# Mixture-of-experts rows: gathered from a plain store by token lists, instead of scattered into expert slots first

## The edit

The normed rows are now also stored in plain order, to `xt_rows`, while the phase ahead of the routing makes them. The routing block compares each row's rank with the numbers 0 to 63 (`mine`) and multiplies the result, on TensorE, with the row's number in the column of its expert (`tokens`): each expert pair's list of row numbers comes out in PSUM. A gather takes a pair's rows from `xt_rows` by this list, the first one still within the routing block. The sums for the ranks are fewer and wider matmuls. What places the extra rows moves into the expert block, and the scatters there (10 in layer 0, 8 in layer 1, as before) skip each row that has a place in the first 64 slots. They run behind the gathers of pairs 0 and 1; pair 2 waits for them, since its buffer is a tile that they read. One gather fewer than before is issued ahead. The 16 zero fills of the part of `xs_rows` that is no longer read are gone.

```diff
+        xt = nc.dram_tensor("xt_rows", [T, D], F32).ap()
...
+        def store_rows(sp, order):
+
+            for i, t in enumerate(order):
+                sp.wait_ge(s_xn, i + 1)
+                sp.dma_start(xt[P * t:P * t + rows_of(t), :], xn[0:rows_of(t), t, :]).then_inc(s_xt, 16)
...
         def clear_slots(eng):

-            slots = [buf[n:n + P, :] for buf in (xs, ys) for n in range(0, SLOTS, P)]
+            slots = [xs[n:n + P, :] for n in range(NE * CAP, SLOTS, P)] + [ys[n:n + P, :] for n in range(0, SLOTS, P)]
...
                     prefetch(sp)
+                    store_rows(sp, ORDER)
...
+        def own_places(dve):
...
+            count = first[:, GROUPS + EXPERTS:]
+            dve.wait_ge(s_router, 16 * len(router_loads))
+            do(dve.tensor_copy(ranks[:, 0:NE], count))
...
+                do(dve.tensor_scalar(numbers[:, k * NT:(k + 1) * NT], count[:, 0:NT], float(P), own_row, ALU.mult, ALU.add))
+
...
-            with ExitStack() as route:
-                route_phase(L, f"m{L}_", moe_sems, scope_alloc(route), gate, posi, xe, tiles, bank,
-                            lambda sp: ring.fill(sp, range(EARLY, RING)))
-            expert_phase(L, moe_sems, ring, tiles)
+            with ExitStack() as inner:
+                al = scope_alloc(inner)
+                xgT = al(f"m{L}_xgT", [P, 2, KC, P])
+                fresh = al(f"m{L}_x_fresh", [P, XBUF - 1, D])
+                xg = [*(fresh[:, b, :] for b in range(XBUF - 1)), xn[:, 0, :]]
+                s_x = moe_sems(*(f"x_{b}" for b in range(XBUF)))
+                tail = route_phase(L, f"m{L}_", moe_sems, al, gate, xe, tiles, bank, lambda sp: ring.fill(sp, range(EARLY, RING)),
+                                   xgT[:, :, :, :].rearrange("p a c n -> p (a c n)"), fresh, xg, s_x)
+                expert_phase(L, moe_sems, al, ring, tiles, xgT, xg, s_x, tail)
+
+        def gather(pool, p, xg, s_x):
+            pool.indirect_dma_start(xg[p % XBUF], None, xt[:, :], bass.IndirectOffsetOnAxis(idx[:, p:p + 1], 0),
+                                    bounds_check=T - 1, oob_is_err=False).then_inc(s_x[p % XBUF], 16)
...
+            mine = fresh[:, 1, 0:lists[0]].rearrange("p (k n) -> p k n", n=CAP)
+            tokens = fresh[:, 1, lists[0]:lists[1]].rearrange("p (k n) -> p k n", n=NE)
...
                 @block.tensor
                 def _(pe):
                     pe.wait_ge(s_M, 1)
-                    for t in range(NT):
-                        for k in range(t):
-                            pe.matmul(ps[:, 5, t * NE:(t + 1) * NE], ones[:, :], M[:, k, :], start=k == 0, stop=False)
-                        pe.matmul(ps[:, 5, t * NE:(t + 1) * NE], later[:, :], M[:, t, :], start=t == 0, stop=True)
+                    cum, chosen = ps[:, 5, 0:NT * NE], M[:, :, :].rearrange("p t e -> p (t e)")
+                    pe.matmul(cum, later[:, :], chosen, start=True, stop=False)
+                    for k in range(1, NT):
+                        last = pe.matmul(cum[:, k * NE:], ones[:, :], chosen[:, 0:(NT - k) * NE], start=False, stop=k == NT - 1)
+                    last.then_inc(s_cum, 1)
                     for k in range(NT):
                         last = pe.matmul(ps[0:NE, 6, 0:1], M[:, k, :], ones[:, 0:1], start=k == 0, stop=k == NT - 1)
-                    last.then_inc(s_cum, 1)
+                    last.then_inc(s_nt, 1)
+                    pe.wait_ge(s_mine, 1)
+                    used = [k * NT + t for k in range(2) for t in range(tiles)]
+                    for n in used:
+                        by_pair = tokens[:, n, :].rearrange("p (a b) -> p b a", b=2)
+                        for half in range(2):
+                            last = pe.matmul(ps[CAP * half:CAP * half + CAP, LIST_BANK, 0:PAIRS], mine[:, n, :], by_pair[:, half, :],
+                                             start=n == used[0], stop=n == used[-1])
+                    last.then_inc(s_list, 1)
                     for k in range(NT):
                         pe.matmul(ps[:, COUNT_BANK, 0:NE], ones[:, :], M[:, k, :], start=k == 0, stop=k == NT - 1)
-                    pe.matmul(ps[:, COUNT_BANK, NE:NE + 1], later[:, :], ones[:, 0:1], start=True, stop=True)
-                    pe.wait_ge(s_nt, 1)
-                    pe.matmul(ps[:, 7, 0:NE], ntb[:, :], expert_tab[:, 0:NE], start=True, stop=True)
-                    pe.matmul(ps[0:NE, 7, 64:65], expert_tab[:, 0:NE], nt[:, :], start=True, stop=True).then_inc(s_base, 1)
-                    pe.wait_ge(s_ind, 1)
-                    pe.matmul(ps[0:1, 6, 0:1], ones[0:NE, 0:1], nt[:, :], start=True, stop=True)
-                    pe.matmul(ps[0:1, 6, 1:NX + 1], expert_tab[:, NE:NE + 1], ind2[:, :], start=True, stop=True).then_inc(s_xe, 1)
+
+                @block.gpsimd
+                def _(pool):
+                    pool.memset(fresh[:, 0, :], 0.0).then_inc(s_fresh, 1)
+                    pool.memset(fresh[:, 1, lists[1]:], 0.0).then_inc(s_fresh, 1)
+                    pool.wait_ge(s_fresh, 2)
+                    pool.wait_ge(s_xt, stored_rows)
+                    pool.wait_ge(s_idx, 1)
+                    gather(pool, 0, xg, s_x)
...
+                    flat_k = lambda ap: ap.rearrange("p k t e -> p (k t) e")
+                    do(dve.tensor_tensor(tokens, flat_k(OH[:, :, :, :]), numbers.unsqueeze(2).to_broadcast([P, 2 * NT, NE]), ALU.mult))
                     dve.wait_ge(s_cum, 1)
-                    both(dve.tensor_scalar(cnt[:, :], ps[0:NE, 6, 0:1], 1.0 / CAP, -1.0, ALU.mult, ALU.add),
-                         dve.tensor_tensor(pr[:, :, :, :], OH[:, :, :, :], two(ps[:, 5, 0:NT * NE].rearrange("p (a b) -> p a b", a=NT)),
-                                           ALU.mult))
+                    tt(pr[:, :, :, :], OH[:, :, :, :], two(ps[:, 5, 0:NT * NE].rearrange("p (a b) -> p a b", a=NT)), ALU.mult)
+                    reduce(num(RK), pr[:, :, :, :], ALU.add)
+                    rank_of = pair_[:, RK, :, :].rearrange("p k t -> p (k t)").unsqueeze(2).to_broadcast([P, 2 * NT, CAP])
+                    dve.tensor_tensor(mine, rank_of, ranks.unsqueeze(1).to_broadcast([P, 2 * NT, CAP]), ALU.is_equal).then_inc(s_mine, 1)
+                    dve.wait_ge(s_nt, 1)
...
+                    dve.wait_ge(s_list, 1)
+                    dve.tensor_scalar(idx[:, :], ps[:, LIST_BANK, 0:PAIRS], float(FAR), None, ALU.add).then_inc(s_idx, 1)
+                    dve.wait_ge(s_idx, 1)
...
+            def bases(pe):
+
+                pe.matmul(ps[:, BASE_BANK, 0:NE], ntb[:, :], expert_tab[:, 0:NE], start=True, stop=True)
+                pe.matmul(ps[0:NE, BASE_BANK, 64:65], expert_tab[:, 0:NE], nt[:, :], start=True, stop=True).then_inc(s_base, 1)
+
+            def extras(pe):
+
+                pe.wait_ge(s_ind, 1)
+                pe.matmul(ps[0:1, BASE_BANK, 0:1], ones[0:NE, 0:1], nt[:, :], start=True, stop=True)
+                pe.matmul(ps[0:1, BASE_BANK, 1:NX + 1], expert_tab[:, NE:NE + 1], ind2[:, :], start=True, stop=True).then_inc(s_extra, 1)
...
+            def places(dve):
...
+                both(dve.scalar_tensor_tensor(out=num(X), in0=num(BASE), scalar=float(-CAP), in1=num(EX), op0=ALU.mult, op1=ALU.add),
+                     dve.scalar_tensor_tensor(out=num(Z), in0=num(BASE), scalar=float(CAP), in1=num(RK), op0=ALU.mult, op1=ALU.add))
+                do(dve.tensor_tensor(num(X), num(X), num(LT), ALU.mult))
+                do(dve.tensor_tensor(num(X), num(X), num(Z), ALU.add))
+                both(dve.tensor_copy(posi[:, :, :], num(X)),
+                     dve.tensor_scalar(num(Z), num(X), float(NE * CAP), ABSENT, ALU.is_lt, ALU.mult))
+                dve.tensor_tensor(posx[:, :, :], num(X), num(Z), ALU.add).then_inc(s_posx, 1)
...
-                        def gather(p):
-                            if p >= XBUF:
-                                pool.wait_ge(s_tx, p - XBUF + 1)
-                            pool.indirect_dma_start(xg[:, p % XBUF, :], None, xs[:, :], bass.IndirectOffsetOnAxis(idx[:, p:p + 1], 0),
-                                                    bounds_check=SLOTS - 1, oob_is_err=False).then_inc(s_x[p % XBUF], 16)
-
+                        for p in range(1, XBUF - 1):
+                            gather(pool, p, xg, s_x)
+                        pool.wait_ge(s_posx, 1)
                         if L == 0:
-                            pool.wait_ge(s_clear, 16 * 2 * (SLOTS // P))
-                        for t in range(tiles):
+                            pool.wait_ge(s_clear, 16 * (SLOTS + NX * CAP) // P)
+                        for t in reversed(range(tiles)):
                             for k in range(2):
                                 r = rows_of(t)
-                                pool.indirect_dma_start(xs[:, :], bass.IndirectOffsetOnAxis(posi[0:r, k, t:t + 1], 0),
-                                                        xn[0:r, t, :], None).then_inc(s_sc, 16)
-                        pool.wait_ge(s_rows, 2)
```

(149 more changed lines are left out.)

10 lines of the change are left out of this document (5 added, 5 removed).

## The computation

```python
def hierarchical_moe(y, w_group, b_group, w_router, b_router, w1, w3, w2):
    xt = y.reshape(B * T, D)
    g_prob = softmax(xt @ w_group + b_group)
    p_group, g_idx = lax.top_k(g_prob, 1)
    e_logits = (xt @ w_router + b_router)[chosen group]
    e_val, e_idx = lax.top_k(e_logits, MOE_TOPK)          # 2 of 8
    e_w = jax.nn.softmax(e_val, axis=-1) * p_group
    ...
    for g in range(MOE_GROUPS):
        a = jnp.einsum('nd,edf->nef', xt, w1[g])
        b = jnp.einsum('nd,edf->nef', xt, w3[g])
        hid = jax.nn.silu(a) * b * gate[:, g, :, None]
        out = out + jnp.einsum('nef,efd->nd', hid, w2[g])
    return out

h = h + mixer(rmsnorm(h, norm_mix[layer]))
h = h + hierarchical_moe(rmsnorm(h, norm_ffn[layer]), ...)
```

## Baseline

| | us |
|---|---|
| median of 3 runs | 1510.11 (1505.88 to 1513.07) |
| the profiled execution | 1516.1, span 1514.2 |
| PE busy | 1230.3 (81%) |
| DVE, ACT, POOL busy | 558.3, 271.8, 196.6 |

### One profiled run, no edit

The page is one execution under the profiler, slowest core; times in us unless marked ns, Lnnn a source line. Parts: engine busy times, 40 slices in busy tenths (PEclk is TensorE's granted clock), DMA queues, the critical chain, the costliest instruction groups (busy, mean ns, idle before and its releaser), DMA issues. The chain is left out here.

```text
span 1514.2 us, 16121 instructions
## 1 busy us (share of the span) xinstructions
PE 1230.3 (81%) x6374; PEld 787.6 (52%) x6374; DVE 558.3 (37%) x1064; ACT 271.8 (18%) x510; POOL 196.6 (13%) x249
## 2 busy tenths in 40 slices
PE   6999898799559987863999969899897379988870
PEld 5785565445435554533788724444545345555540
DVE  2301476532402211117389952744522312211114
ACT  3001544411011111002122222011021011101101
POOL 1110121100032221112000020010000222211112
PEclk9999899899669999995999979999998589999996
DMA  8200159961469999946324000000470669999975
GB/s 263 92 15 1 17 160 323 308 279 73 173 227 410 417 418 418 418 196 220 94 70 149 9 0 0 0 0 1 157 305 0 263 250 418 418 416 418 415 248 188
DMA packets 72119, 312.31 MB, mean 206 GB/s; under 512 B 27528, under 2 KB 28040, under 8 KB 45352
## 3 DMA queue, kind: packets, MB, share of 16 engines
q1 hardware_dynamic: 57256, 276.80, 47.5%
q0 software_dynamic: 14464, 33.89, 6.2%
q10 hardware_dynamic: 320, 0.52, 0.1%
HBM read 299.97 MB, written 53.08 MB: 233 GB/s over the span
## 5 line engine op out<-in xcount | busy, mean ns | idle before, releaser
L594 PE MATMUL ps<-m_w,m_xgT 128*64 128x256 f32 x1056 | 251.1, 393 | 46.9 <-DMA m_w<-in_moe_w 41.7
L595 PE MATMUL ps<-m_w,m_xgT 128*64 128x256 f32 x1056 | 251.9, 394 | 0.0
L594 PEld LDWEIGHTS ps<-m_w,m_xgT 128*64 128x64 f32 x1056 | 147.0, 142 | 143.7 <-issue 83.0
L1662 PE MATMUL ps<-yT_c,c_w 128*128 128x264 f32 x640 | 147.0, 394 | 0.6 <-PEq L827 0.6
L595 PEld LDWEIGHTS ps<-m_w,m_xgT 128*64 128x64 f32 x1056 | 147.0, 142 | 0.0
L612 PE MATMUL ps<-m_w,m_hT 128*64 128x512 f32 x264 | 126.3, 601 | 16.9 <-issue 15.5
L1662 PEld LDWEIGHTS ps<-yT_c,c_w 128*128 128x128 f32 x640 | 124.0, 194 | 23.2 <-issue 1.5
L613 PE MATMUL ps<-m_w,m_hT 128*64 128x512 f32 x264 | 127.4, 605 | 0.0
L671 POOL DMA_INDIRECT ys_rows<-rows,m_y_rows x64 | 63.7, 995 | 368.4 <-DVE rows L642 363.1
L638 DVE COPY m_hT<-ps 128x128 f32<-128x128 f32 x66 | 19.2, 291 | 246.7 <-PE ps L604 246.7
L625 ACT ACTIVATE m_sg<-ps 64x256 f32<-64x256 f32 x66 | 24.8, 376 | 386.0 <-PE ps L595 386.0
(11 more groups left out here) (324 smaller groups left out, 1701.3 us busy)
## 6 DMA issues: line engine op xcount, KB each, us to landing
m_w<-in_moe_w SPq DMA_DIRECT2D x198, 1024.0 KB, 25.8
xs_rows<-in_zeros SPq DMA_DIRECT2D x24, 512.0 KB, 16.1
ys_rows<-in_zeros SPq DMA_DIRECT2D x24, 512.0 KB, 40.0
c_w<-in_wc SPq DMA_DIRECT2D x20, 512.0 KB, 3.6
a_w<-in_wa SPq DMA_DIRECT2D x13, 512.0 KB, 5.6
qkT<-in_a_w_out SPq DMA_DIRECT2D x8, 512.0 KB, 50.0
wo_c<-in_c_w_out SPq DMA_DIRECT2D x8, 512.0 KB, 6.7
h<-in_x SPq DMA_DIRECT2D x4, 512.0 KB, 7.6
```

Source lines behind the costliest of these rows:

```text
L594: pe.matmul(ps[C, bank, 0:HID], x[:, c, :], w1[r][:, c, :], start=c == 0, stop=c == KC - 1)
L595: last = pe.matmul(ps[UP, bank, 0:HID], x[:, c, :], w3[r][:, c, :], start=c == 0, stop=c == KC - 1)
L1662: last = pe.matmul(ps[:, 2 * s + n, 0:HT], wr[:, j % R, c, :], yT[:, c, n * HT:(n + 1) * HT], start=c == 0, stop=c == KC - 1)
```

## Measured

New time over old: 0.9854, so faster.

| | before | after |
|---|---|---|
| median of 4 runs, us | 1511.59 | 1489.84 |
| lowest to highest, us | 1505.88 to 1513.33 | 1489.03 to 1494.32 |
| ratio to before | | 0.9854, 95% interval 0.9814 to 0.9895 |
| span of the profiled execution, us | 1514.2 | 1487.1 |

The change makes the kernel 1.5% faster, about 22 us. The forecast was 1474 us, so some 16 us of the expected gain are missing.

The account below looks back on a forecast made before the run. The prediction took the weight stream to bound each expert block, restarting once the first expert's products free a place. From 1510 us it took 40 saved at the two block heads and added 4 coming back: 1474 us, range 1463 to 1489.

Parts of the forecast that it names:

- What bounds the expert blocks: In each expert block: the weight stream at 410 to 418 GB/s; time saved before the first rows reach TensorE counts fully.
- the ring: Places for loaded expert weights: six experts wait at block start; loading resumes when the first expert's products free a place.
- the sum: Whole kernel: 1510 us before, less 40 saved over both layers, plus 4 that come back, gives 1474 us.
- How much earlier the first pair comes: First rank sum to first transposes: 14.8 us instead of 34.6 in layer 0, 13.7 instead of 33.7 in layer 1.
- The 20 list products: Routing block, layer 0: products making the row lists, put at 0.28 us each, about 6 us.
- What comes back: Expert blocks: third pair, gathered after all scatters, lands under the full weight stream; 2 us lost per layer.
- The strongest way to no gain: Both layers: third pair's gather lands 20 us late, TensorE and stream stall, time 1512 us; chance of the same 0.04.
- The total: Whole kernel: 1474 us forecast, 1463 to 1489, with a chance of 0.94 that it is faster.
- Side effects: Row stores in plain order and dropped zero fills: claimed to lie off the path, with no term in the forecast.

## Review

### Why the prediction missed

**The main cause.** The change lets TensorE begin the expert work about 20 us earlier in each of the two expert blocks, and then makes it wait 7.4 us, in each, for the third pair of rows, whose gather stands behind all the scatters of extra rows. With that gather moved ahead of the scatters (and two scatters of one row tile left out) the kernel ran at 0.9762 of the time before, with it behind the scatters of that row tile and ahead of the other six at 0.9775, against 0.9854 for the change as made: the wait holds some 12 to 14 us of 1512. The forecast had allowed 4 us for it. With the first three gathers put back behind the scatters and all else of the change kept, the ratio was 0.9985, with an interval of 0.9965 to 1.0005: the earlier gathers are the gain, but for some 5 us at most.

**What bounds the expert blocks: right, but not one for one.** The prediction said that the weight stream does, at 410 to 418 GB/s, that it starts again only when the first expert frees a place in the ring, and that time won ahead of that therefore comes out of the total one for one. Without the wait for the third pair, the stretch from the first rank sum to the combine block became 19.5 and 17.0 us shorter than before, for first transposes 21.3 and 19.6 us earlier. So some 2 us per layer, which the sum put at nothing, are lost on the way. With the first three gathers behind the scatters, 7.0 us won at the two heads gave 2.5, so the loss does not hang on gathering early. No experiment isolates it, and its cause stays open.

**How much earlier the first pair comes: right in sum, because two errors cancel.** Forecast was 14.8 us from the first rank sum to the first transposes in layer 0, measured were 13.3; in layer 1 13.7 and 14.0. The 20 list products were put at 0.28 us each, 6 us, from products with 128 columns of weights that took 0.47 us each. They took 2.33 us together, 0.12 us each. Against that, 3.5 us were allowed for the gather, and it took 6.3: it was issued 1.0 us after its indices were ready, landed 4.2 us later, and the transposes began 1.1 us behind the landing, with other products of the expert block ahead of them. That the sum came out is luck.

**What comes back: the step that failed.** The prediction saw that the third pair would be gathered only after all the scatters, some 16 us into the block, and land under the full weight stream, and allowed 2 us per layer. The place was right and the size was not. The gather was issued at 428.67 us and took 8.6 us to land; TensorE was ready near 429.9, and waited 7.4 us. The weight stream lost 5.9 us by it in layer 0, and the stage 6.3 us (5.4 in layer 1). Most of the rows to size it with were there. In the kernel before, the transposes of the third pair stood 20.4 us behind those of the first (433.17 to 453.56), and that is when TensorE would ask for it:

```profile
453.56 1.16 PE L586 MATMUL ps<-ident,rows 128*128 128x128 f32 x8
```

The scatters and the wait for them took 15.6 us. The prediction took its landing times, a median of 8.5 us and up to 29.4, from all transfers of the slot buffer, zero fills and scatters among them; the 32 gathers alone took 3.4 to 10.5 us, with a median of 8.6, and 29.4 us was a plain load of an extra tile. With the 3.7 us by which the first scatter follows the first transposes in the changed kernel (410.05 to 413.70) 15.6 and 8.5 us make 27.8 us, 7.4 more than the 20.4. The prediction named the durations and did not subtract one chain from the other. The 3.7 us could not be read before the change; the first gather had a part in them, since the routing block ended only after it had landed: with no gather in that block the scatters came 3.1 us nearer to the first rank sum.

**The strongest way to no gain** had this same wait, at 20 us in each layer. It came true in kind at 7.4 us.

**The total.** The forecast had 40 us won less 4 that come back. 40.9 us won at the heads, less 11.7 us for the third pair, less 4.5 us not isolated, make 24.7 us by the stages; the medians moved by 21.8 us. Of the 15.8 us between the forecast and the median of 1489.84, the third pair is 7.7 (11.7 less the 4 allowed) and the loss not isolated is 4.5. Another 2.9 lie between the medians and the stages of the profiled executions, and 1.6 in the median before, 1511.59 where the sum began at 1510; the 0.9 us more at the heads count against them. With 11.7 us in place of the 4 and all else as forecast, the sum would have been 1481.7 us. That lies within the predicted range, from 1463 to 1489, so the third pair is half of what is missing and not all of it.

**Side effects: as forecast, within 5 us.** Storing the rows in plain order and dropping sixteen zero fills of half a megabyte were said to lie off the path. The kernel with the first three gathers last has both, and is as slow as the kernel before within its interval, whose lower end leaves room for 5 us.

### What to carry to other kernels

When a transfer that starts a pipeline is pulled forward, list the next few transfers of the same kind with their issue times, and subtract from each the time at which its consumer, which is now earlier too, will ask for it. A long row of small issues in one queue, each about 1.3 us here, is cheap only behind everything that somebody is about to wait for. And a gather that used to land in an idle window of the DMA engines must be priced at its time under the stream.

### What the runs showed of the hardware

**An indirect gather under the weight stream.** From issue to landing, first the gather of the third pair (128 rows of 4 KB at most) in the changed kernel, with loads of 3 MB issued 1.5 to 2.5 us ahead of it, then the gathers of the second and third pairs in the kernel with all gathers last, where no weights were moving. The view is that of the index tile, in stretches with these gathers alone:

```profile
DMA to landing us min/median/max: 8.6/8.6/8.6
```

```profile
DMA to landing us min/median/max: 3.5/4.4/5.4
```

The first gather of that kernel, issued 1.3 us ahead of these two, landed in 3.4 us. The Trainium skill, "DMA: Bandwidth & Descriptors", section "Anatomy of one DMA — SWDGE (gpsimd) path", fits 2.0 us plus the bytes at 436 GB/s to one such transfer, 3.2 us for 512 KB as an estimate; the 3.4 us of this trace agree with it. The 8.6 us (9.3 in layer 1) are for a gather that shares the engines. The same page, in "Queues, rings and completion order", says that each DMA engine takes turns between the queues it has work for, a packet at a time. By that rule a gather is slowed by the stream but does not stand behind all of its bytes. This trace does not show the gather getting ahead of them: the three loads landed at 431.1, 433.9 and 437.1 us and the gather at 437.3, and 8.6 us are close to the 7.5 us that 3 MB (3.15 million bytes) take at 418 GB/s. It does not settle the rule either, since the gathers of two pairs were in flight beside the loads.

**Products into two halves of the columns.** The list products alternate between output partitions 0 to 63 and 64 to 127. The 40 passes of the 20 products took 2.33 us at a granted clock of 0.50 (1.2 GHz), 58 ns a pass, where the ten passes of five products with 128 weight columns took 2.34 us, 234 ns a pass, at the same clock. The Trainium skill, "TensorE: Matmul & The Clock Gate", section "Part 3: Packing small matmuls — row/col tiling", says that products at different column positions of the array run at the same time. These rows fit that, but they do not show it, since the columns that stream through are also 16 instead of 32, and since loading the weights fills nearly all of either stretch: 2.22 us for the 40 loads of 64 columns, 56 ns each, and 2.21 us for the ten of 128 columns, 221 ns each. Ten passes with 32 columns of weights and one streamed column, all into the same output partitions, took 0.69 us, 69 ns each, without any such alternation.

**A pause lowers the clock.** The granted clock was 0.99 from 416.72 to 426.72 us, ahead of the 7.4 us wait for the third pair, then 0.86 and 0.79 in the next two stretches of 10 us, and 1.00 in the one behind them. The first output products behind the wait took 1.12 and 0.93 us where they take 0.59. In the kernel without the wait the first three of these stretches stood at 0.94, 1.00 and 1.00. These levels are means of stretches at 1.2 and at 2.4 GHz.
